# The second mixer's attention: scores by half arrays, p and V whole in fp32

### What is the reference?

```python
def fox_attention(q, k, v, log_f):
    ...
        s = jnp.einsum('bqhd,bkhd->bhqk', qi, k).astype(jnp.float32) * scale
        s = s + ci[..., None] - c[:, :, None, :]
        p = masked_softmax(s, mask)
        return jnp.einsum('bhqk,bkhd->bqhd', p.astype(v.dtype), v)
    ...
def nsa_attention(q, k_c, v_c, k_s, v_s, k_w, v_w, gates, pe, w1, w2):
    ...
        return gi[..., 0:1] * o_c + gi[..., 1:2] * o_s + gi[..., 2:3] * o_w
```

### What was edited?

The two heads of a pair stand on the two halves of the array's rows, with the high and low parts of q and k in separate tiles, and three 64-row matmuls for each head, the heads alternating, replace two 128-row ones. p is no longer split: its transpose goes whole into `pBT` (fp32, four buffers), V stays whole, and two products with 64 output columns each are issued in turn into the two halves of the output partitions: selected and window branch for nsa, the two heads for fox. A pair of fox is now two heads of one block. GpSimd's division in fox gets a second scalar that is one. The copies of keys by DMA change from swaps of halves to duplicates of `ks` and `kw`; the compressed scores take 12 matmuls for a pair of heads instead of 16; the 104 filling blocks are spread anew over the steps.

```diff
-                    out, block = ps[:, s % 2, 0:w], q[:, b * P:b * P + P]
-                    pe_.matmul(out, block, key[:, 0, 0:w], start=True, stop=False)
-                    last = pe_.matmul(out, block, key[:, 1, 0:w], start=False, stop=kind != "fox")
+                    for i, (x, y) in enumerate(((0, 0), (0, 1), (1, 0))):
+                        for hh in range(2):
+                            rows = slice(HD * hh, HD * hh + HD)
+                            last = pe_.matmul(ps[:, hh, 0:w], q[rows, x, b * P:b * P + P], key[rows, y, 0:w],
+                                              start=i == 0, stop=i == 2 and kind != "fox")
...
-                        for moving in (pth, ptl):
...
-                                last = pe_.matmul(ps[:, bank, cols], v,
-                                                  moving[:, k % 2, j, :, :].rearrange("p i q -> p (i q)"),
-                                                  start=start, stop=stop)
...
+                        for j in range(b + 1):
+                            for hh in range(2):
+                                last = pe_.matmul(ps[HD * hh:HD * hh + HD, bank, b * P:b * P + P], fvs[:, j, hh, :],
+                                                  pBT[:, k % 4, j, hh, :], start=first and j == 0, stop=j == b == NB - 1)
...
+                    for j in range(b + 1):
+                        for br in range(2):
+                            last = pe_.matmul(ps[HD * br:HD * br + HD, bank, c:c + 2 * P], vst[:, br, j, g, :],
+                                              pBT[:, (k - 1 + br) % 4, j, :, :].rearrange("p i q -> p (i q)"),
+                                              start=first and j == 0, stop=k == end and j == b)
...
-                            pool.tensor_scalar(ptile(s)[:, 0:w], ptile(s)[:, 0:w], fcB[:, s:s + 1], None, ALU.mult
+                                pool.tensor_scalar(part, part, fcB[:, s:s + 1], invc[:, 0:1], ALU.mult,
+                                                   ALU.mult).then_inc(B["scaled"], 1)
...
-                            dve.tensor_tensor(ptl[:, j % 2, 0:n, s % 2, :],
-                                              ps[:, 2 + s % 2, 0:n * P].rearrange("p (j q) -> p j q", q=P),
-                                              pth[:, j % 2, 0:n, s % 2, :].bitcast(f32), ALU.subtract
-                                              ).then_inc(B["lo"], 1)
```

More of the change, by code:

```diff
@@ L403, in build @@
             PAIRS += [(br, t, b) for b in range(NB) for br in ("slc", "win")]
-            PAIRS += [("fox", t, c) for c in range(4)]
+            PAIRS += [("fox", t, b) for b in range(NB)]
         NPAIR = len(PAIRS)
         def item(s):
[L409 to L412, removed]
+            kind, t, b = PAIRS[s // 2]
+            return kind, t, s % 2, b
         def nsa_at(t):
@@ L418, in fox_at, with conv_parts, conv_rows, conv_scale @@
             return 12 * t + 8
-        CONV = [("ks", 0, kst[:, 0, 0, :]), ("q0", 0, qst[:, 0, :]), ("q0", 1, qst[:, 1, :]), ("kw", 0, kst[:, 1, 0, :])]
-        CONV_AT = [-1] * 4
+        CONV = [("ks", 0), ("q0", None), ("kw", 0)]
+        CONV_AT = [-1] * 3
         for t in range(4):
+            if t == 2:
+                CONV += [("ks", 1), ("kw", 1)]
+                CONV_AT += [nsa_at(t) - 4, nsa_at(t) - 4]
             if t:
[L425 to L439, removed]
+                CONV += [(f"q{t}", None)]
+                CONV_AT += [nsa_at(t) - 3]
+            CONV += [(f"fk{t}", None), (f"fq{t}", None)]
+            CONV_AT += [nsa_at(t) + 5, nsa_at(t) + 6]
+        CONV_OF = {name_h: i for i, name_h in enumerate(CONV)}
+        def conv_parts(name):
+            if name[0] == "k":
+                return kst[:, name == "kw", 0, :], kst[:, name == "kw", 1, :]
+            buf = {"q": qst, "fk": fks, "fq": fqs}[name[:-1]]
+            return buf[:, 0, :], buf[:, 1, :]
+        def conv_rows(h):
+            return slice(0, P) if h is None else slice(HD * h, HD * h + HD)
+        def conv_scale(name):
+            return slq[:, int(name[1]):int(name[1]) + 1] if name[0] == "q" else 1.0
         def halves(h):
@@ L476, in build @@
             FILLS += [(nsa_at(t) + 4 * c + 3, "nsa", t, c) for c in range(2)]
-            FILLS += [(fox_at(t) + 2 * c + 1, "fox", t, c) for c in range(2)]
+            FILLS += [(fox_at(t) + 3, "fox", t, 0)]
         def fill_of(k):
             kind, t, c = PAIRS[k]
-            return 4 * t + (2 + c // 2 if kind == "fox" else c // 2)
+            return 3 * t + (2 if kind == "fox" else c // 2)
         def added(o):
@@ L508, in _, with double @@
         def _(sp):
-            def swap(name, h):
-                made, other = (fks[:, h, 0, :], fks[:, h, 1, :]) if name[0] == "f" else [kst[:, name == "kw", v, :] for v in (0, 1)]
-                done, _ = swap_sem(name, h)
+            def double(name, h):
+                part = kst[:, name == "kw", :, :].bitcast(f32)
+                own, other = halves(h)
                 sp.wait_ge(B["conv_lo"], CONV_OF[name, h] + 1)
-                sp.dma_start(other[0:HD, :].bitcast(f32), made[HD:P, :].bitcast(f32)).then_inc(done, 16)
-                sp.dma_start(other[HD:P, :].bitcast(f32), made[0:HD, :].bitcast(f32)).then_inc(done, 16)
+                sp.dma_start(part[other, :, :], part[own, :, :]).then_inc(DOUBLED[name], 16)
             def head_pair(t, n):
@@ L541, in load @@
                                          .rearrange("a p c -> (a p) c")).then_inc(raw_ready[n % RAW], 16)
-                    for (name, h), after in SWAPS if p in ("in_b", "out_b") else []:
+                    for (name, h), after in DOUBLES if p in ("in_b", "out_b") else []:
                         if after == n - mix_unit:
-                            swap(name, h)
+                            double(name, h)
                     if n == 0:
@@ L610, in _ @@
                         pool.dma_start(cpe[rows, kv * 32:kv * 32 + 32], pe[kv]).then_inc(ld_cmp, 16)
-                for buf in (kca[:, :, :], kcb[:, :, :], vcs[:, :, :, :], csr[:, :]):
+                for buf in (kcd[:, :, :, :, :], vcs[:, :, :, :], csr[:, :]):
                     fill(pool.memset(buf.bitcast(f32), 0.0))
+                for t in range(4):
+                    for h in range(2):
+                        fill(pool.memset(slq[HD * h:HD * h + HD, t:t + 1], 1.0 / SLOPE[2 * t + h]))
                 fill(pool.memset(gluv[:, :, :], 0.0))
@@ L634, in _ @@
                 for k in range(STEPS_B):
[L635 to L639, removed]
-                            pool.tensor_scalar(ptile(s)[:, 0:w], ptile(s)[:, 0:w], fcB[:, s:s + 1], None, ALU.mult
[L641 to L645, removed]
+                    if 0 <= k - 1 < NPAIR:
+                        j = k - 1
+                        pool.wait_ge(B["fac"], j + 1)
+                        for s in (2 * j, 2 * j + 1):
+                            kind, t, hh, b = item(s)
+                            part = ptile(s)[:, 0:P * (b + 1)]
+                            if kind == "fox":
+                                pool.tensor_scalar(part, part, fcB[:, s:s + 1], invc[:, 0:1], ALU.mult,
+                                                   ALU.mult).then_inc(B["scaled"], 1)
+                            else:
+                                c = HD * b + 32 + 3 * (2 * t + hh) + (1 if kind == "slc" else 2)
+                                pool.tensor_scalar(part, part, fcB[:, s:s + 1], gates[:, c:c + 1], ALU.mult, ALU.mult
+                                                  ).then_inc(B["scaled"], 1)
                     for t in range(4):
@@ L910, in convert @@
                 def convert(i):
-                    name, h, dst = CONV[i]
-                    own, _ = halves(h)
+                    name, h = CONV[i]
+                    rows = conv_rows(h)
                     act.wait_ge(evac[p], UNIT[name] + 1)
@@ L916, in convert @@
                         act.wait_ge(B["s"], dest_free(name))
-                    if name in ("ks", "kw") and h == 1:
+                    if h == 1:
                         act.wait_ge(B["s"], 2 * (nsa_at(1) + 8))
@@ L920, in convert, with values @@
                         act.wait_ge(B["hid"], 2)
-                    act.activation(dst[own, :], zrow(name)[own, :], ACT.Copy, scale=conv_scale(name, h)
+                    if name == "q0":
+                        act.wait_ge(const_b, 1)
+                    act.activation(conv_parts(name)[0][rows, :], zrow(name)[rows, :], ACT.Copy, scale=conv_scale(name)
                                    ).then_inc(B["conv_hi"], 1)
[L924 to L930, removed]
+                def values(bank, out):
+                    return act.activation(out.rearrange("p b h d -> p (b h d)"), ps[:, bank, :], ACT.Copy)
+                convert(0)
                 act.wait_ge(B["forget"], 1)
@@ L956, in mix_b @@
                 for g in range(2):
-                    own, other = halves(g)
```

(105 more changed lines are left out.)

98 lines of the change are left out of this document (41 added, 57 removed).

### What does the profiler show before the change?

The page is one execution under the profiler, slowest core; times in us unless marked ns, Lnnn a source line. Parts: engine busy times, 40 slices in busy tenths (PEclk is TensorE's granted clock), DMA queues, the critical chain, the costliest instruction groups (busy, mean ns, idle before and its releaser), DMA issues.

```text
span 1752.0 us, 22112 instructions
## 1 busy us (share of the span) xinstructions
PE 1665.5 (95%) x8026; PEld 1350.5 (77%) x8026; DVE 873.8 (50%) x1407; ACT 704.9 (40%) x1163; POOL 168.5 (10%) x235
## 2 busy tenths in 40 slices
PE   8999989999999999999888999999998899999996
PEld 6766768888878887887775888888876688888884
DVE  3543456777743336566645444443227544444224
ACT  4445344444432235676654333323226422233221
POOL 1032000000000022555510000000002000000000
PEclk9999999999999999999999999999999899999998
DMA  4211122222233252121111322233331122222331
GB/s 171 73 49 37 60 84 97 96 96 96 96 92 97 89 146 72 39 61 49 49 49 48 108 96 96 96 96 96 97 97 37 42 99 98 97 96 86 106 96 48
DMA packets 56004, 145.90 MB, mean 83 GB/s; under 512 B 14032, under 2 KB 18800, under 8 KB 55680
## 3 DMA queue, kind: packets, MB, share of 16 engines
q1 hardware_dynamic: 54528, 141.58, 25.2%
q0 software_dynamic: 688, 2.31, 0.6%
q10 hardware_dynamic: 720, 1.10, 0.2%
HBM read 139.72 MB, written 2.10 MB: 81 GB/s over the span
## 4 chain that ended last, share of the span: by engine, by line
PE 86%; DVE 5%; ACT 4%; POOL 2%; issue 1%; DMA 0%; ACTq 0%; DVEq 0%
PE ps L1567 26%; PE ps L1568 25%; PE ps L1569 25%; ACT whi L685 1%; POOL wlo L658 1%; DVE x L1239 1%; PE ps L1889 1%; PE ps L1927 1%; DVE hlo L1222 1%; ACT hhi L792 1%; PE ps L1874 1%; DVE mt L1233 1%; PE ps L1875 1%; PE ps L1663 1%; POOL pB L644 1%
## 5 line engine op out<-in xcount | busy, mean ns | idle before, releaser
L1567 PE MATMUL ps<-hhi,whi 128*128 128x512 f32 x1456 | 587.0, 403 | 26.7 <-DVE hlo L1222 22.8
L1076 DVE TENSOR_TENSOR wlo<-raw,whi 128x1024 fp32r<-128x1024 f32 x245 | 300.1, 1225 | 552.5 <-ACT whi L685 549.9
L1568 PE MATMUL ps<-hlo,whi 128*128 128x512 f32 x1456 | 571.8, 393 | 0.0
L1569 PE MATMUL ps<-hhi,wlo 128*128 128x512 f32 x1456 | 571.4, 392 | 0.0
L685 ACT ACTIVATE whi<-raw 128x1024 fp32r<-128x1024 f32 x258 | 273.1, 1058 | 612.8 <-PE ps L1569 612.4
L1567 PEld LDWEIGHTS ps<-hhi,whi 128*128 128x128 f32 x1456 | 276.5, 190 | 103.6 <-issue 21.1
L1568 PEld LDWEIGHTS ps<-hlo,whi 128*128 128x128 f32 x1456 | 276.4, 190 | 60.0 <-issue 5.8
L1569 PEld LDWEIGHTS ps<-hhi,wlo 128*128 128x128 f32 x1456 | 276.2, 190 | 58.5
L1567 PE MATMUL ps<-ahi,whi 128*128 128x512 f32 x528 | 205.5, 389 | 1.9 <-DVE wlo L1076 1.9
L1568 PE MATMUL ps<-alo,whi 128*128 128x512 f32 x528 | 205.4, 389 | 0.0
L1569 PE MATMUL ps<-ahi,wlo 128*128 128x512 f32 x528 | 205.4, 389 | 0.0
(11 more groups left out here) (287 smaller groups left out, 1643.6 us busy)
## 6 DMA issues: line engine op xcount, KB each, us to landing
raw<-w_up_b SPq DMA_DIRECT2D x88, 512.0 KB, 3.4
raw<-w_up_a SPq DMA_DIRECT2D x44, 512.0 KB, 3.4
raw<-w_in_b SPq DMA_DIRECT2D x23, 512.0 KB, 3.7
raw<-w_in_a SPq DMA_DIRECT2D x19, 512.0 KB, 3.5
raw<-w_down_b SPq DMA_DIRECT2D x16, 512.0 KB, 3.4
raw<-w_out_a SPq DMA_DIRECT2D x8, 512.0 KB, 3.4
raw<-w_down_a SPq DMA_DIRECT2D x8, 512.0 KB, 3.4
raw<-w_out_b SPq DMA_DIRECT2D x8, 512.0 KB, 3.5
```

The costliest lines, as they stand in the source:

```text
L1076: dve.tensor_tensor(wlo[n % SPL][:, :], raw[n % RAW][:, :], whi[n % SPL][:, :].bitcast(f32), ALU.subtract).then_inc(lo_done, 1)
L1567: pe_.matmul(out, wh, hi, start=start, stop=False)
L1568: pe_.matmul(out, wh, lo, start=False, stop=False)
L1569: return pe_.matmul(out, wl, hi, start=False, stop=stop)
```

### How fast was the old version?

| what | value |
|---|---|
| time, median of 3 (range) | 1753.8 us (1751.52 to 1754.61) |
| profiled execution, its span | 1753.75 us, 1752.0 us |
| PE busy in the span | 1665.5 us (95%) |
| DVE, ACT, POOL busy | 873.8, 704.9, 168.5 us |
| share of PE in the chain that ended last | 86% |
| GpSimd division of 128x512 with one scalar (fox, L640) | 1565 ns |
| the same with two scalars (nsa, L644) | 777 ns |
| `ptl` on DVE (L1467), whole kernel | 96 instructions, 43.3 us |

### Faster or slower?

New time over old: 1.0018, so close to no change.

The changed kernel takes 1757.17 us (median of 20 runs, 1755.61 to 1758.98) against 1753.76 us before: a ratio of 1.0018, 95% interval 1.0009 to 1.0026. It is slower by some 3.4 us, a small difference but clear of its uncertainty. The profiled execution spans 1756.0 us against 1752.0 us.

What follows compares the result with a forecast made beforehand. TensorE was taken to bound the kernel. Products -1 us, scores -5 us, compressed scores -2 us and division waits -2 us, with about 2 us given back at the mixer's start, sum to -8 us: 1746 us, range 1736 to 1755.

Steps and rivals of the forecast that it cites:

- TensorE bounds the kernel: Where the change acts, TensorE is busy for 95% of the span, so only what TensorE itself gains counts.
- VectorE's 43.3 us for the low part of p: VectorE's work on p's low part, 43.3 us, was taken to lie beside the path.
- A side-by-side pair of fp32 products: Products: a side-by-side pair of 256 columns costs 0.48 us, like the four fp32r matmuls replaced; -1 us from all products.
- The scores gain 0.1 us in each of 48 steps: Scores: three pairs of half-array matmuls replace four matmuls per pair of heads; wide blocks gain more; -5 us.
- the compressed scores 2 us: Compressed scores: they lose 16 matmuls of about 0.12 us, for -2 us.
- 0.13 us to enter the form: Half-array groups: entering the form costs some 0.13 us, added to the side-by-side time; at 384 columns, 0.54 us plus 0.13 us.
- -2 us behind GpSimd's division: Transposes of p: of their 8.2 us wait behind GpSimd's division, about 2 us was expected to be saved.
- +2 us at the start: Mixer's start: the later conversion of kw and its copy by DMA give back about 2 us of the gain.
- The strongest way to the other side: Scores: row halves' weight loads don't overlap, gain gone, entry paid every step, first scores wait; about 1758 us; slower: 0.16.

### Why was the prediction wrong?

The prediction was 1746 us, faster by 8 us; the kernel takes 1757.2 us, 3.4 us slower, outside the range of 1736 to 1755 us.

The main cause: every passage of TensorE from one array form (whole, row halves, column halves) to another costs about 0.1 us, and the change put 140 of them between the mixer's scores and products, where there had been none. The matmuls that were changed did become cheaper, by 5.4 to 8.5 us, but the matmuls around them, which nobody touched, became 9.8 to 12.9 us dearer (the range is time that can be booked under the transposes or under the products next to them): the projection blocks 3.8 us, the transposes of p 2.1 to 4.8 us, the mask and the small work 3.9 to 4.3 us. TensorE's work in the mixer rose by 4.4 us, its idle time fell by 0.6 us, and the mixer took 3.8 us longer. At a passage the load of the next weights begins only with its own matmul (0.001 to 0.03 us ahead of it in 114 passages), while between whole-array matmuls it begins a median of 0.22 us ahead, while the matmul before still runs. With the same matmuls in an order that has 49 more passages, TensorE's work in the mixer rose by a further 6.1 us and the kernel to 1763.96 us; the same reordering in the kernel before, where all matmuls stand on the whole array, left it at 1751.64 us against 1753.45 us. With the scores alone put back on the whole array, 78 passages fewer, the kernel took 1754.3 us, as long as the kernel before; there the scores cost 5.4 us more again and all other work of TensorE 5.9 us less, and 2.9 us came back through shorter waits.

Point by point:

- *TensorE bounds the kernel, and VectorE's 43.3 us for the low part of p lie beside the path.* Right. VectorE was busy 54.7 us less over the kernel, and the time rose with TensorE's work.
- *A side-by-side pair of fp32 products costs as much as the four fp32r matmuls that it replaces: -1 us.* About right for the groups' own time: counted from their first start to the next instruction, the products went from 35.0 to 32.0 us, but some 3 us of the 35.0 us is time of the transposes ahead of them; without it they stood at 32.2 and 32.0 us.
- *The scores gain 0.1 us in each of 48 steps, 5 us, and the compressed scores 2 us.* Nearly right in the same sense: -3.7 us (0.08 us for each step) and -1.8 us. The 0.1 us did not follow from the prediction's own figures, which give 0.05 us at 384 columns (0.72 against 0.54 and 0.13 us). Nor did wide blocks gain most of it: from 128 to 512 columns the scores gained 0.9, 0.7, 0.9 and 1.2 us in all, stretches of low clock included.
- *0.13 us to enter the form.* This is the step that failed. It was to be the whole price of going into the half-array form and out again, read from groups of the first mixer, each measured from its first start to the start of the instruction behind it. A group read so leaves out what the change of form does to its neighbours, a term that the prediction put at nothing: the last transpose before half-array products takes 0.202 us until the next start instead of 0.109 us, and the first projection matmul behind half-array scores takes 0.337 us instead of 0.233 us. Inside the group, too, it was more: 0.73 us for the six scores at 384 columns, where 0.67 us was forecast. The groups' own times came out 5.4 to 8.5 us lower, for -8 us forecast, and the missing term was +9.8 to +12.9 us, larger than the whole gain.
- *Waits: -2 us behind GpSimd's division, +2 us at the start.* The net was nearly right (-0.6 us for 0), its parts were not, so this is in part luck. The transposes' waits, nearly all of them behind the division, fell from 9.2 to 3.4 us in the mixer, and the start gave nothing back; instead the scores, which now need VectorE's minimum of both heads before the first of them can begin, wait for it 13.7 us instead of 5.0 us. With the scores alone put back, that wait was 7.7 us and the kernel took 1754.3 us.
- *The strongest way to the other side, about 1758 us: the two weight loads don't overlap, and the entry is paid in every step.* The time was nearly met, by one half of the reason. The loads do overlap: those of the two row halves begin 0.004 us apart and last 0.18 us each in the scores at 384 columns, and the six narrowest score matmuls take 0.48 us together, 0.08 us each, where whole-array matmuls of 32 columns stand 0.11 us apart. The passage is paid in every step.

The Trainium skill, in "TensorEngine Tiling (Array Packing)", section "Tiling Modes", says under its key properties that a change of the tiling mode, not merely of the tile, drains TensorE, and that different tiles load weights and multiply in parallel. The trace agrees with both: a passage costs 0.12 to 0.15 us in the run that has more of them, with no weights loaded ahead across it, and the two row halves' loads begin 0.004 us apart and their matmuls 0.003 us. The page gives no price for the drain.

What stays open: the split of a passage's price between leaving one form and entering the next was only read from the starts in the trace, and no run separated passages from row halves to column halves from those by way of the whole array. Nor did a run with fewer passages and equal waits show the time come back: the one that grouped the products of two query blocks had only 20 passages fewer, waited 7.2 us more and took 1764.85 us.

### What carries over to other kernels?

Read the price of a half-array group from its neighbours too: from the start of the last whole-array matmul before it to the second start behind it, and count the passages in the stream, not the groups. By these prices a half-array form that saves 0.1 to 0.2 us in a step that enters and leaves it does not pay; groups of the same form that stand together, or long ones, should, but no run here shows that. And before transposes, products or scores are bunched to save passages, look at the waits: in this pipeline a less even spread of the work cost 6 to 8 us, part of it through the clock.

### What did the runs show of the hardware?

- A change of array form in a busy stream of matmuls costs about 0.1 us: 9.8 to 12.9 us for 140 (0.07 to 0.09 us each) on the matmuls around the groups in the changed kernel, 6.1 us for 49 (0.12 us each) with more of them, 0.15 us each in one step of that run. Part of it appears before the group, part inside and part behind it.
- Across such a change the next weights are not loaded ahead: in the 114 passages of the changed kernel without a wait or a low clock, the load begins 0.001 to 0.03 us before its own matmul, and between whole-array matmuls a median of 0.22 us before it.
- The part ahead of a half-array group was the same for both data types. A passage from whole-array fp32r matmuls into fp32r half-array scores adds 0.095 us (the last of the compressed scores takes 0.206 us until the next start instead of 0.111 us), one from fp32 transposes into fp32 half-array products 0.093 us; and going from fp32 transposes to fp32r products on the whole array is free (0.230 us for the last and the first together, 0.109 and 0.120 us inside their groups).
- Two fp32 products on column halves run side by side: 16 records of 128 columns take 1.02 us until the scores start (737.69 to 738.71 us of the changed kernel), 0.064 us each with the passage, where whole-array fp32 records of 512 columns in the first mixer stand 0.43 us apart, 0.11 us for 128 columns.
- Less even work went with a lower clock: in the two runs with the most idle time in the mixer (28.4 and 25.0 us against 21.2 us) the clock stood at 1.2 GHz for 23.9 and 20.5 us of it against 13.65 us.
